# The gate of differential attention: a Silu on ScalarE, or an exponent on ScalarE with an addition, a reciprocal and a product on VectorE

## The chip, the core and the metric

The kernel runs on one core of a Trainium2 chip. TensorE (PE in the rows) multiplies matrices, VectorE (DVE) and ScalarE (ACT) work elementwise, GpSimd (POOL) helps, SyncE (SP) issues the transfers. The metric is the device time of one execution in microseconds (us), lower is better; the profile is one further execution with the hardware profiler on.

## The reference, cut to what matters

The program is a chain of layers over 512 tokens of width 1024: retention, differential attention, a feed-forward network, a mix of latent attention and a gated delta rule, a second feed-forward network. The change lies in the second layer. There each of 8 heads gives an output of 512 tokens by 128 numbers, and a gate of the same shape, projected from the layer's input, multiplies it:

```python
sc = jnp.einsum('bqhtd,bkhtd->bhtqk', q_i, kf) * scale
p = jax.nn.softmax(jnp.where(mask, sc, neg), axis=-1)
w = p[:, :, 0] - lam * p[:, :, 1]
...
o = rmsnorm(o, sub_norm_b[j]) * (1.0 - lambda_init)
y = (o * jax.nn.silu(gate)) @ w_out_b[j]
```

`silu(g)` is `g / (1 + exp(-g))`. So 8 chunks of 128 by 512 gate numbers need it, one chunk per head.

## The kernel before, in words

Every engine has its own instruction stream, written out by hand; semaphores order the streams against each other. The stage of the change is one loop of steps `s`, written once per engine. A step handles one item, which is 128 queries of one head (32 items, 4 per head; item b of a head sees 128(b+1) keys). One item passes through the engines over several steps:

- PE, step s: the two score products of item s into PSUM (these wait for the exponents of item s-2), then one eighth of a gate chunk (three products of 512 columns), then the transposes of the weights of item s-2, another eighth of the gate chunk, and the product of item s-3 with the values. Line 2287 and line 2298 call `gate_step`. The gate chunks have a single PSUM bank (`DIFF_GATE_BANKS = [4]`), so the first product of chunk c+1, at step 4c+4, waits for `gate_free`, that is until VectorE has taken chunk c out of that bank.
- DVE, step s: the negated maximum of the scores of item s (line 1539); at steps 4, 8, ... the gate chunk times the inverse norm from PSUM into one of two buffers `SG` (line 1546, this frees the bank); then for item s-1 the reciprocal of the sums (line 1555, two columns), the coefficient (line 1558) and the difference of the two softmax maps `DW` (line 1564). At step 4h+7 comes the scaling of a head's output out of PSUM (line 1571), at 4h+8 its sums of squares (1576, 1578), at 4h+9 the normalisation (1582), at 4c+11 the product with the gate into `TMP` (line 1590), at 4c+12 the low part `DYL` (line 1595).
- ACT, step s: two exponents of item s with their sums (line 1056), at steps 0, 9, 17 and 25 the high part of a weight unit (`hi`, line 881), the copy of the transposed weights of item s-2 out of PSUM (line 1068), copies and squares of heads (1073, 1079, 1087). At steps 8, 16, 24 and 32 it applies Silu to two gate chunks (line 1083).
- POOL: at the same four steps the low part of the weight unit (line 747), which waits for the high part, and an inverse root per head (line 796).

Exp and Silu lie in different tables of ScalarE; where the stream goes from one to the other the build places a table load. Exp is used in every step, Silu at four steps in pairs, so that two chunks share a change of tables. The functions Copy and Square need none. After the loop PE projects the gated heads (line 2314, `k_ready=(yl_done, 16)`: product k waits for the low part of head k; the last head is turned between the first 42 products and the rest), and the feed-forward network follows; its own Silu stands on line 1114.

The lines of the gate before:

```python
if s >= 8 and s % 8 == 0 and s // 8 <= j_diff_gate.units:
    for c in (s // 4 - 2, s // 4 - 1):
        act.wait_ge(gate_free, GATE0 + c + 1)
        nc.scalar.activation(SG[:, c % 2, 0:SEQ], SG[:, c % 2, 0:SEQ], ACT.Silu).then_inc(silu_done, 1)
```

Of the kernel before, what the change touches and what calls it, by code (L numbers as in the profile page):

```python
# [6 lines left out]
ALU = mybir.AluOpType  # L7
ACT = mybir.ActivationFunctionType
AX = mybir.AxisListType
P = 128  # L10
D = 1024
KC = D // P
SEQ = 512
# [3 lines left out]
NT = SEQ // P  # L17
EPS = 1e-6
NEG = -float(2.0 ** 100)
HEADS = 8  # L20
# [50 lines left out]
def build(nc, A, out):  # L71
    ctx = ExitStack()
    with ctx:
        def sem(name):
            return ctx.enter_context(nc.semaphore(name))
# [21 lines left out]
        SG = place("sg", [P, 2, TOK], "tmp")  # L97
# [40 lines left out]
        COEF = place("coef", [P, 2], "inv_sum")  # L138
        SSQ = place("ssq", [P, NT], "coef")
        DSQ = place("diff_sq", [P, NT, P], None, over="sq")  # L140
        HH = place("hidden_hi", [P, FFN_PARTS[0], TOK], arena, F32R)
        HL = place("hidden_lo", [P, FFN_PARTS[0], TOK], "hidden_hi", F32R)
        MISC = place("mix_misc", [P, TOK], arena)
# [112 lines left out]
        hh_done, hl_done = sem("hidden_hi_done"), sem("hidden_lo_done")  # L256
        row_half_done = [sem(f"row_half{i}") for i in range(2)]
        sig_done = sem("sigmoid_done")
        s_out = sem("out_stored")
        fill_free = [sem(f"fill_free{i}") for i in range(2)]  # L260
        gate_stored = [sem(f"gate_stored{i}") for i in range(4)]
# [33 lines left out]
        j_diff_gate, j_diff_out = job(4, chunks=0), job(4)  # L295
# [579 lines left out]
        def _(act):  # L875
# [99 lines left out]
            for h in range(HEADS + 2):  # L975
# [5 lines left out]
                for e in range(2):  # L981
                    n = 2 * (h - 2) + e
# [65 lines left out]
            for s in range(ITEMS + HEAD_LAG):  # L1048
                if s < ITEMS:
                    h, b = s // NT, s % NT  # L1050
                    n = P * (b + 1)
                    act.wait_ge(da_max, s + 1)
                    if s >= 2:
                        act.wait_ge(da_w, s - 1)
                    for t in range(2):
                        nc.scalar.activation(DE[:, s % 2, t, 0:n], PS[:, 2 * (s % 2) + t, 0:n], ACT.Exp,
                                             bias=NEGM[:, s % 2, t:t + 1],
                                             accum_out=ESUM[:, s % 2, t:t + 1]).then_inc(da_e, 1)
                if s in (0, 9, 17, 25):
                    hi(j_diff_gate.unit0 + s // 8 + 2)  # L1060
                if ("item", s - 2) in turn_no:
                    g = s - 2
                    no = turn_no["item", g]
                    act.wait_ge(da_t, no + 1)
                    if g >= 2:
                        act.wait_ge(da_pv, g - 1)
                    n = P * (g % NT + 1)
                    nc.scalar.activation(DWT[:, g % 2, 0:n], PS[:, DIFF_TURN_BANK, 0:n], ACT.Copy).then_inc(da_wt, 1)
                if s >= HEAD_LAG and (s - HEAD_LAG) % NT == 0:
                    g = (s - HEAD_LAG) // NT  # L1070
                    no = turn_no["head", g]
                    act.wait_ge(da_t, no + 1)
                    nc.scalar.activation(DQK[:, g, :], PS[:, DIFF_TURN_BANK, :], ACT.Copy).then_inc(da_wt, 1)
                if s >= 7 and (s - 7) % NT == 0 and (s - 7) // NT < HEADS:
                    h = (s - 7) // NT
                    act.wait_ge(da_on, 2 * h + 1)
                    if h:
                        act.wait_ge(da_ve, 2 * h)
                    nc.scalar.activation(DSQ[:, :, :], DON[:, h % 2, :, :], ACT.Square).then_inc(da_sq, 1)
                if s >= 8 and s % 8 == 0 and s // 8 <= j_diff_gate.units:  # L1080
                    for c in (s // 4 - 2, s // 4 - 1):
                        act.wait_ge(gate_free, GATE0 + c + 1)
                        nc.scalar.activation(SG[:, c % 2, 0:SEQ], SG[:, c % 2, 0:SEQ], ACT.Silu).then_inc(silu_done, 1)
                if s >= 11 and (s - 11) % NT == 0 and (s - 11) // NT < HEADS:
                    c = (s - 11) // NT
                    act.wait_ge(y_done, 16 + c + 1)
                    nc.scalar.activation(DYH[:, c, :], TMP[:, c % 2, 0:SEQ], ACT.Copy).then_inc(yh_done, 1)
# [246 lines left out]
        def _(dve):  # L1334
# [198 lines left out]
            for s in range(ITEMS + HEAD_LAG):  # L1533
# [14 lines left out]
                if 1 <= s <= 4 * HEADS:  # L1548
                    g = s - 1
                    h, b = g // NT, g % NT  # L1550
                    n = P * (b + 1)
                    dve.wait_ge(da_e, 2 * g + 2)
                    if b == 0 and h >= 2:
                        dve.wait_ge(da_on, 2 * (h - 1) - 1)
                    nc.vector.reciprocal(RSUM[:, h % 2, b, :], ESUM[:, g % 2, :]).then_inc(da_c, 1)
                    dve.wait_ge(da_c, 2 * g + 1)
                    dve.wait_ge(da_w, g)
                    nc.vector.scalar_tensor_tensor(out=COEF[:, 0:1], in0=ESUM[:, g % 2, 0:1],  # L1558
                                                   scalar=RSUM[:, h % 2, b, 1:2], in1=LAMS[:, 5:6],
                                                   op0=ALU.mult, op1=ALU.mult).then_inc(da_c, 1)  # L1560
                    dve.wait_ge(da_c, 2 * g + 2)
                    if g >= 2:
                        dve.wait_ge(da_t, turn_no["item", g - 2] + 1)
                    nc.vector.scalar_tensor_tensor(out=DW[:, g % 2, 0:n], in0=DE[:, g % 2, 1, 0:n], scalar=COEF[:, 0:1],
                                                   in1=DE[:, g % 2, 0, 0:n], op0=ALU.mult, op1=ALU.add).then_inc(da_w, 1)
                if s >= 7 and (s - 7) % NT == 0 and (s - 7) // NT < HEADS:
                    h = (s - 7) // NT
                    dve.wait_ge(da_pv, NT * (h + 1))
                    if h >= 2:
                        dve.wait_ge(da_t, turn_no["head", h - 2] + 1)  # L1570
                    nc.vector.tensor_tensor(DON[:, h % 2, :, :], PS[:, 6 + h % 2, :].rearrange("p (t n) -> p t n", t=NT),
                                            RSUM[:, h % 2, :, 0:1].to_broadcast([P, NT, P]), ALU.mult).then_inc(da_on, 1)
# [10 lines left out]
                                            RSTD[:, 0:NT].unsqueeze(2).to_broadcast([P, NT, P]), ALU.mult).then_inc(da_on, 1)  # L1583
                if s >= 11 and (s - 11) % NT == 0 and (s - 11) // NT < HEADS:
                    c = (s - 11) // NT
                    dve.wait_ge(silu_done, 16 + c + 1)
                    dve.wait_ge(da_wt, turn_no["head", c] + 1)
                    if c >= 2:
                        dve.wait_ge(yl_done, 16 + c - 1)
                    nc.vector.scalar_tensor_tensor(out=TMP[:, c % 2, 0:SEQ], in0=DQK[:, c, :], scalar=LAMS[:, 6:7],  # L1590
                                                   in1=SG[:, c % 2, 0:SEQ], op0=ALU.mult, op1=ALU.mult).then_inc(y_done, 1)
# [11 lines left out]
            def ffn_dve(name, number, after):  # L1603
# [3 lines left out]
                for part, (jg, jd) in enumerate(ffns[name]):  # L1607
# [4 lines left out]
                    def body(i, j):  # L1612
                        for m in range(2):
                            slot, uses = chunk_of(jg, i, j, m)
                            dve.wait_ge(done, tick_of(jg, i, j, m))
                            if j % 2 == 0:
                                nc.vector.tensor_tensor(halves(SG[:, m, 0:width]), acc(slot, width), halves(RSTDB[:, 0:width]),  # L1617
                                                        ALU.mult).then_inc(ps_free[slot], 1)
                            else:
                                nc.vector.tensor_tensor(halves(TMP[:, m, 0:width]), halves(SG[:, m, 0:width]),  # L1620
                                                        acc(slot, width), ALU.mult).then_inc(ps_free[slot], 1)
                        for m in range(2):
                            n = h0 + 4 * i + 2 * (j // 2) + m
                            if j % 2 == 0:
                                dve.wait_ge(silu_done, 24 + n + 1)
                                last = nc.vector.tensor_tensor(SG[:, m, 0:width], SG[:, m, 0:width], RSTDB[:, 0:width],
                                                               ALU.mult)
                                last.then_inc(silu_scaled, 1)
                            else:
                                dve.wait_ge(hh_done, n + 1)  # L1630
                                nc.vector.tensor_tensor(HL[:, n - h0, 0:width], TMP[:, m, 0:width],
                                                        HH[:, n - h0, 0:width].bitcast(F32), ALU.subtract).then_inc(hl_done, 1)
                        if j % 2 == 0:
                            dve.wait_ge(silu_scaled, h0 + 4 * i + j + 2)
# [1102 lines left out]
```

## Time and profile before

| What | Value |
|---|---|
| Median of 3 runs | 2179.4 us (2177.9 to 2179.85) |
| Profiled execution, its own time | 2190.0 us |
| Its span, first to last instruction | 2188.0 us |
| TensorE busy, granted clock over the span | 94%, 0.965 |
| VectorE, ScalarE, GpSimd busy | 38%, 34%, 36% |
| The stage of the change | about 610 to 764 us of the span |

The profile is read from the page (shares of the span), the chain of work that ended last (which instruction, followed backwards, held up the end), and the timeline of one engine. In a timeline row stand the start in us, the length in us, engine, line, operation, output<-inputs with their shapes, a count, and in brackets how long the engine stood idle ahead of it and what ended that idleness. The profiled execution is 0.5% longer than the median run.

### The profile page before, as it was taken

What the parts mean: (1) busy time and instruction counts of PE and PEld (TensorE: products, weight loads), DVE (VectorE), ACT (ScalarE), POOL (GpSimd) and SP (SyncE); (2) the same over time, 40 slices, a digit from 0 to 9 for tenths busy, and PEclk for the clock granted to TensorE, in tenths of its full rate; (3) what the DMA queues carried; (4) which work ended last, traced back from release to release, by engine and by line L of the source; (5) the groups of instructions that cost most, each with busy time, mean ns of one, the idle gap of its engine ahead of it and who ended that gap; (6) DMA issues with size and microseconds to landing.
All of it is one profiled execution on the core that took longest, in us unless ns stands there. A gap on an engine that the chain in (4) does not pass through costs nothing.

```text
span 2188.0 us, 31436 instructions
## 1 busy us (share of the span) xinstructions
PE 2067.5 (94%) x13672; PEld 1766.9 (81%) x13672; DVE 821.6 (38%) x1270; ACT 736.6 (34%) x1089; POOL 781.7 (36%) x248
## 2 busy tenths in 40 slices
PE   7999999979988889999999989997998899999998
PEld 6898888859856669999999867896776688888886
DVE  3400675144466544210222142183465454211222
ACT  5332223245645534221223253332222233222222
POOL 4433222444321154334334330134224244434432
PEclk9999999999999989999999999997899999999999
DMA  5222221322310022223223421131013133223222
GB/s 167 97 95 94 73 68 58 96 87 77 97 39 29 31 77 78 78 83 110 78 75 99 108 68 42 46 99 44 21 55 112 40 96 97 92 85 113 94 63 75
DMA packets 170033, 171.48 MB, mean 78 GB/s; under 512 B 16924, under 2 KB 160664, under 8 KB 169896
## 3 DMA queue, kind: packets, MB, share of 16 engines
q1 hardware_dynamic: 168492, 167.25, 24.1%
q8 instruction: 108, 1.77, 0.3%
q10 hardware_dynamic: 1404, 2.23, 0.3%
q14 instruction: 29, 0.24, 0.0%
HBM read 163.17 MB, written 6.29 MB: 77 GB/s over the span
## 4 chain that ended last, share of the span: by engine, by line
PE 87%; DVE 4%; issue 3%; ACT 2%; POOL 2%; DMA 0%; ACTq 0%; SPq 0%; DVEq 0%; POOLq 0%
PE ps L2048 85%; PE ps L2050 2%; POOL w_lo L747 1%; ACT w_hi L881 0%; ACT diag L909 0%; DMA x_rows<-in_x 0%; DVE gdn_x L1917 0%; POOL stat L764 0%; DVE gdn_inv_t L1900 0%; POOL gdn_small L830 0%; POOL gdn_small L828 0%; DVE coef L1558 0%; DVE sg L1546 0%; DVE mla_q L1724 0%; ACT u_hi L935 0%
## 5 line engine op out<-in xcount | busy, mean ns | idle before, releaser
L747 POOL TENSOR_TENSOR w_lo<-w_raw,w_hi 128x2048 fp32r<-128x2048 f32 (+3 forms) x157 | 674.9, 4301 | 954.9 <-ACT w_hi L881 948.6
L2048 PE MATMUL ps<-u_hi,w_hi 128*128 128x512 f32 (+1 forms) x1904 | 596.8, 353 | 37.9 <-DVE sg L1546 12.3
L2048 PE MATMUL ps<-u_lo,w_hi 128*128 128x512 f32 (+1 forms) x1904 | 588.9, 349 | 0.0
L2048 PE MATMUL ps<-u_hi,w_lo 128*128 128x512 f32 (+1 forms) x1904 | 587.9, 349 | 0.0
L2048 PEld LDWEIGHTS ps<-u_hi,w_hi 128*128 128x128 f32 x1904 | 335.9, 193 | 85.3 <-issue 30.8
L2048 PEld LDWEIGHTS ps<-u_hi,w_lo 128*128 128x128 f32 x1904 | 334.8, 192 | 42.1 <-issue 0.9
L2048 PEld LDWEIGHTS ps<-u_lo,w_hi 128*128 128x128 f32 x1904 | 335.2, 192 | 38.9 <-issue 1.2
L881 ACT ACTIVATE w_hi<-w_raw 128x2048 fp32r<-128x2048 f32 (+3 forms) x157 | 279.5, 1782 | 180.7 <-PE ps L2048 171.3
L2048 PE MATMUL ps<-hidden_hi,w_hi 128*128 128x264 f32 (+1 forms) x528 | 141.1, 321 | 0.0
L2048 PE MATMUL ps<-hidden_lo,w_hi 128*128 128x264 f32 (+1 forms) x528 | 141.0, 322 | 0.0
L2048 PE MATMUL ps<-hidden_hi,w_lo 128*128 128x264 f32 (+1 forms) x528 | 140.8, 321 | 0.0
L2048 PE MATMUL ps<-w_lo,u_hi 128*128 128x256 f32 x384 | 107.9, 281 | 0.0
L2048 PE MATMUL ps<-w_hi,u_lo 128*128 128x256 f32 x384 | 107.9, 281 | 0.0
L2048 PE MATMUL ps<-w_hi,u_hi 128*128 128x256 f32 x384 | 107.6, 280 | 0.0
L1643 DVE SCALAR_TENSOR_TENSOR residual<-ps,residual 128x528 f32<-128x528 f32 (+1 forms) x32 | 22.4, 700 | 209.9 <-PE ps L2048 209.9
L1620 DVE TENSOR_TENSOR tmp<-sg,ps 128x528 f32<-128x528 f32 (+1 forms) x44 | 30.5, 696 | 173.9 <-PE ps L2048 173.8
L2048 PEld LDWEIGHTS ps<-hidden_lo,w_hi 128*128 128x128 f32 x528 | 87.7, 188 | 8.0
L2048 PEld LDWEIGHTS ps<-hidden_hi,w_lo 128*128 128x128 f32 x528 | 87.6, 188 | 7.7
L2048 PEld LDWEIGHTS ps<-hidden_hi,w_hi 128*128 128x128 f32 x528 | 87.4, 188 | 7.9
L1617 DVE TENSOR_TENSOR sg<-ps,rstd_row 128x528 f32<-128x528 f32 (+1 forms) x44 | 30.5, 699 | 167.1 <-PE ps L2048 167.0
L1116 ACT ACTIVATE hidden_hi<-tmp 128x528 fp32r<-128x528 f32 (+1 forms) x44 | 28.2, 641 | 177.2 <-DVE tmp L1620 177.2
L1114 ACT ACTIVATE sg<-sg 128x528 f32<-128x528 f32 (+1 forms) x44 | 28.1, 640 | 173.4 <-DVE sg L1617 173.4
(370 smaller groups left out, 2917.1 us busy)
## 6 DMA issues: line engine op xcount, KB each, us to landing
w_raw<-in_w_in_a SPq DMA_DIRECT2D x23, 1024.0 KB, 5.1
w_raw<-in_ffn_w_gate SPq DMA_DIRECT2D x22, 1024.0 KB, 5.3
w_raw<-in_ffn_w_up SPq DMA_DIRECT2D x22, 1024.0 KB, 5.3
w_raw<-in_w_in SPq DMA_DIRECT2D x17, 1024.0 KB, 5.2
w_raw<-in_ffn_w_down SPq DMA_DIRECT2D x16, 768.0 KB, 4.5
w_raw<-in_ffn_w_down SPq DMA_DIRECT2D x16, 640.0 KB, 4.0
w_raw<-in_w_out_a SPq DMA_DIRECT2D x8, 1024.0 KB, 5.1
w_raw<-in_w_kv SPq DMA_DIRECT2D x8, 1024.0 KB, 5.4
```

Of the source, the lines that this page charges most:

```text
L747: pool.tensor_tensor(WL[:, u % RAWS, part], RAW[:, u % RAWS, part], WH[:, u % SPLITS, part].bitcast(F32), ALU.subtract).then_inc(lo_done, 1)
L881: nc.scalar.activation(WH[:, u % SPLITS, part], RAW[:, u % RAWS, part], ACT.Copy).then_inc(hi_done, 1)
L1114: nc.scalar.activation(SG[:, m, 0:width], SG[:, m, 0:width], ACT.Silu).then_inc(silu_done, 1)
L1116: nc.scalar.activation(HH[:, 4 * i + 2 * (j // 2) + m, 0:width], TMP[:, m, 0:width], ACT.Copy).then_inc(hh_done, 1)
L1617: nc.vector.tensor_tensor(halves(SG[:, m, 0:width]), acc(slot, width), halves(RSTDB[:, 0:width]), ALU.mult).then_inc(ps_free[slot], 1)
L1620: nc.vector.tensor_tensor(halves(TMP[:, m, 0:width]), halves(SG[:, m, 0:width]), acc(slot, width), ALU.mult).then_inc(ps_free[slot], 1)
L1643: nc.vector.scalar_tensor_tensor(out=halves(RES[:, k, cols]), in0=acc(slot, width), scalar=0.5, in1=halves(RES[:, k, cols]), op0=ALU.mult, ...
L2048: return nc.tensor.matmul(o, a, b, start=start, stop=stop, **kw)
L2050: return nc.tensor.transpose(o, x, IDENT[0:n, 0:n])
```

## The change

ScalarE computes, one chunk at a time at steps 5, 9, 13, ... (4c+5), the exponent of the negated chunk into a buffer of its own. VectorE, at step 4c+6, adds one, takes the reciprocal in place and multiplies it with the chunk in `SG`, each waiting for the one in front. The two new buffers `GEX` lie over `DIAG` and over `SUMSQ`, which this loop doesn't use. The product with the head waits for the new semaphore `gate_ready` in place of `silu_done`, and the later count of `silu_done` is lowered by the 8 Silus that are gone.

```diff
+        GEX = [place("gate_exp0", [P, SEQ], None, over="diag"), place("gate_exp1", [P, SEQ], None, over="sumsq")]
...
(ScalarE)
-                if s >= 8 and s % 8 == 0 and s // 8 <= j_diff_gate.units:
-                    for c in (s // 4 - 2, s // 4 - 1):
-                        act.wait_ge(gate_free, GATE0 + c + 1)
-                        nc.scalar.activation(SG[:, c % 2, 0:SEQ], SG[:, c % 2, 0:SEQ], ACT.Silu).then_inc(silu_done, 1)
+                if s >= 5 and (s - 5) % NT == 0 and (s - 5) // NT < HEADS:
+                    c = (s - 5) // NT
+                    act.wait_ge(gate_free, GATE0 + c + 1)
+                    if c >= 2:
+                        act.wait_ge(gate_ready, c - 1)
+                    nc.scalar.activation(GEX[c % 2][:, :], SG[:, c % 2, 0:SEQ], ACT.Exp, scale=-1.0).then_inc(gate_exp, 1)
...
(VectorE, behind the difference of item s-1)
+                if s >= 6 and (s - 6) % NT == 0 and (s - 6) // NT < HEADS:
+                    c = (s - 6) // NT
+                    dve.wait_ge(gate_exp, c + 1)
+                    nc.vector.tensor_scalar(GEX[c % 2][:, :], GEX[c % 2][:, :], 1.0, None, ALU.add).then_inc(gate_added, 1)
+                    dve.wait_ge(gate_added, c + 1)
+                    nc.vector.reciprocal(GEX[c % 2][:, :], GEX[c % 2][:, :]).then_inc(gate_inverted, 1)
+                    dve.wait_ge(gate_inverted, c + 1)
+                    nc.vector.tensor_tensor(SG[:, c % 2, 0:SEQ], SG[:, c % 2, 0:SEQ], GEX[c % 2][:, :],
+                                            ALU.mult).then_inc(gate_ready, 1)
...
-                    dve.wait_ge(silu_done, 16 + c + 1)
+                    dve.wait_ge(gate_ready, c + 1)
...
-                                dve.wait_ge(silu_done, 24 + n + 1)
+                                dve.wait_ge(silu_done, 16 + n + 1)
```

## Rows read from the trace of the kernel before

**Rows 1.** The page: shares of the chain that ended last, by engine.
```profile
PE 87%; DVE 4%; issue 3%; ACT 2%; POOL 2%; DMA 0%; ACTq 0%; SPq 0%; DVEq 0%; POOLq 0%
```

**Rows 2.** The chain, 745 to 748 us: start, us, what.
```profile
745.03 1.28 ACT L1083
746.33 1.15 ACT sg L1083 x2
747.48 0.49 ACT diff_wt L1068
```

**Rows 3.** Timeline of ScalarE at step 8 and 9.
```profile
643.25 1.28 ACT L1083 ACT_TABLE_LOAD   x1
...
645.72 1.28 ACT L1056 ACT_TABLE_LOAD   x1
647.01 0.47 ACT L1056 ACTIVATE diff_exp<-ps,neg_max 128x256 f32<-128x256 f32 x1
647.92 1.91 ACT L881 ACTIVATE w_hi<-w_raw 128x2048 fp32r<-128x2048 f32 x1
```

**Rows 4.** Timeline of VectorE: step 6, step 7, and step 15.
```profile
634.80 0.48 DVE L1564 SCALAR_TENSOR_TENSOR diff_w<-diff_exp,coef 128x256 f32<-128x256 f32 x1
637.47 1.23 DVE L1539 TENSOR_REDUCE neg_max<-ps 128x2 f32<-128x1024 f32 x1 [2.18 <-PE ps L2048]
...
672.42 1.22 DVE L1539 TENSOR_REDUCE neg_max<-ps 128x2 f32<-128x1024 f32 x1 [2.73 <-PE ps L2048]
```

**Rows 5.** Timeline of VectorE: steps 9, 10 and 11.
```profile
644.85 0.69 DVE L1539 TENSOR_REDUCE neg_max<-ps 128x2 f32<-128x512 f32 x1 [1.65 <-PE ps L2048]
...
650.05 4.67 DVE L1564 SCALAR_TENSOR_TENSOR diff_w<-diff_exp,coef 128x256 f32<-128x256 f32 x1
654.65 1.21 DVE L1539 TENSOR_REDUCE neg_max<-ps 128x2 f32<-128x1024 f32 x1
```

**Rows 6.** Timeline of GpSimd, step 9.
```profile
649.91 4.54 POOL L747 TENSOR_TENSOR w_lo<-w_raw,w_hi 128x2048 fp32r<-128x2048 f32 x1 [5.62 <-ACT w_hi L881]
```

**Rows 7.** Groups by line and shape, whole span, VectorE: busy us, mean ns.
```profile
L1555 DVE RECIPROCAL inv_sum<-exp_sum 128x2 f32<-128x2 f32 x32 | 4.9, 154 | 0.0
L1799 DVE RECIPROCAL gdn_small<-gdn_small 128x40 f32<-128x40 f32 x1 | 0.4, 403 | 0.0
```

**Rows 8.** Single lines: duration in ns min/median/max, first and last start.
```profile
L1340 DVE COPY sumsq<-sq x8: 417/425/4084, 379.2 to 2133.6; 128x512 f32<-128x512 f32 x6, 128x528 f32<-128x528 f32 x2
L1343 DVE TENSOR_TENSOR sumsq<-sumsq,sq x50: 677/693/4922, 382.9 to 2176.9; 128x512 f32<-128x512 f32 x36, 128x528 f32<-128x528 f32 x14
```

**Rows 9.** Timeline of TensorE: first products behind an idle stretch.
```profile
610.21 0.80 PE L2048 MATMUL ps<-diff_qk 64*128 64x128 f32 x4 [4.73 <-DVE diff_qk L1513]
...
611.50 0.80 PE L2048 MATMUL ps<-u_hi,w_hi 128*128 128x512 f32 x1
...
659.09 0.80 PE L2048 MATMUL ps<-u_hi,w_hi 128*128 128x512 f32 x1 [2.13 <-DVE sg L1546]
...
694.61 0.50 PE L2048 MATMUL ps<-u_hi,w_hi 128*128 128x512 f32 x1 [2.12 <-DVE sg L1546]
```

**Rows 10.** Timeline of VectorE: steps 12, 13 and steps 20, 21.
```profile
658.36 0.68 DVE L1546 TENSOR_TENSOR sg<-ps,rstd_row 128x512 f32<-128x512 f32 x1
...
664.00 0.69 DVE L1539 TENSOR_REDUCE neg_max<-ps 128x2 f32<-128x512 f32 x1 [2.46 <-PE ps L2048]
...
693.87 0.68 DVE L1546 TENSOR_TENSOR sg<-ps,rstd_row 128x512 f32<-128x512 f32 x1
...
698.05 0.69 DVE L1539 TENSOR_REDUCE neg_max<-ps 128x2 f32<-128x512 f32 x1 [0.99 <-PE ps L2048]
```

**Rows 11.** Timeline of TensorE at the stage's end.
```profile
746.03 0.63 PE L2050 MATMUL ps<-ident,diff_w 128*128 128x128 f32 x4 [1.50 <-DVE diff_w L1564]
```

**Rows 12.** Timeline of VectorE at the stage's end.
```profile
748.17 0.69 DVE L1582 TENSOR_TENSOR diff_norm<-diff_norm,rstd 128x512 f32<-128x512 f32 x1 [0.90 <-POOL rstd L796]
...
753.13 0.68 DVE L1595 TENSOR_TENSOR diff_y_lo<-tmp,diff_y_hi 128x512 fp32r<-128x512 f32 x1
```

More of the change, by code:

```diff
@@ L258, in build @@
         sig_done = sem("sigmoid_done")
+        gate_inverted = sem("gate_inverted")
+        gate_exp, gate_added, gate_ready = sem("gate_exp_done"), sem("gate_exp_added"), sem("gate_scaled")
         s_out = sem("out_stored")
```

## The prediction

> **What bounds the kernel now.** I read the page first: the chain that ended last lies on PE for 87% and on VectorE for 4% [rows 1]. Over the whole span, work on VectorE and ScalarE is cheap. So the question is whether this holds inside the stage of differential attention, which is short steps that go round PE, VectorE and ScalarE. There the timelines say no. Once in four steps PE stands idle for about 2 us until VectorE has taken a gate chunk out of its single bank (released by line 1546) [rows 9], and the first reduction of the step ahead of that is what VectorE itself begins with. In the rest of a head the reductions wait for PE, with VectorE idle 2.18 and 2.73 us ahead of the reduction of the head's last item [rows 4]. That idle time is the cover under which new work on VectorE can hide. At step 10 (and 18 and 26, the same pattern) there is none: line 1564, 0.48 us long elsewhere [rows 4], takes 4.67 us, until GpSimd's `w_lo` is through, and the next reduction follows without a gap [rows 5, 6].
>
> The Silus lie in pairs at steps 8, 16, 24 and 32. Each pair has a load of 1.28 us ahead of it, and the first three another behind it [rows 3]. In the chain one such place appears by itself, the last: load 1.28, two Silus 1.15, then the copy that PE waits for [rows 2].
>
> **The change, part by part.**
>
> ScalarE, removed: seven table loads of 1.28 us and four pairs of Silu. Added: eight exponents, about as long as a Silu (0.6 us each); the negation is a scale inside the instruction and needs no table beyond the one that line 1056 uses. They stand behind the copy of an odd step, where ScalarE then waits for the next maximum, so I cost them at nothing. Without that cover each would cost 0.6. One table load comes back in the feed-forward network (line 1114, 1.28 us, once). PE has other PSUM slots to fill there, so I take nothing (bounds 0 and 1.3).
>
> What the removal gives: the maximum of step 9 is ready at 644.85 + 0.69 = 645.54 [rows 5], but its exponents start at 647.01 [rows 3]. That is 1.47 us of delay. PE doesn't feel it directly. But `w_hi` stands behind these exponents, and `w_lo` on GpSimd behind `w_hi`. Without the loads `w_lo` ends at 649.91 + 4.54 - 1.47 = 652.98 [rows 6]. Then lines 1558 and 1564 follow, done at about 653.5 in place of 654.72 (650.05 + 4.67). So VectorE comes free 1.2 us earlier, at steps 10, 18 and 26.
>
> By the Trainium skill (ScalarE: Activation LUTs, "What ACT_TABLE_LOAD costs") a change of tables costs 2.66 us in all, a load of 1283 ns and a drain of about 1380 ns. By that figure the two loads of a pair would hold 2.8 us more and removing them would give some 8 us more over the three places; the trace agrees with the 1.28 but shows no drain, since the exponent starts at 647.01, 0.01 us behind the load that began at 645.72.
>
> VectorE, added: per chunk an addition, a reciprocal and a product, all 128x512, from SBUF to SBUF, in series.
> - Addition with a constant: like the copy of one input of the same size, 0.42 us [rows 8]. Bounds 0.42 and 0.69.
> - Product of two inputs: 0.69 us, as line 1343 [rows 8].
> - Reciprocal: no row has this size. The two sizes there are take 154 ns for 2 columns and 403 ns for 40 [rows 7], so 249 ns for 38 columns, 6.55 ns each. Carried to 512: 403 + 472 x 6.55 = 3.49 us. Bounds: below, 0.69, if it streamed like any other instruction of 512 columns [rows 8]; above, 403 / 40 = 10.1 ns a column with nothing fixed, 5.2 us. I take 3.5, because both rows are of the same instruction and their slope is far from what a streaming one would show.
>
> Together 0.42 + 3.5 + 0.69 = 4.6 us per chunk, 37 us in all, in front of the reduction of the next step. They stand behind line 1564 at step 4c+6.
>
> For the reciprocal the Trainium skill (VectorE: DVE Perf Modes, "First, the fixed hardware budget") says that it is an iterative divide with a repeat count of 8. Read as 8 cycles a column at the page's 0.96 GHz, an estimate from that page, 512 columns take 4.3 us and the sum below becomes 33 in place of 27; the trace's 6.55 ns is 6.3 such cycles.
>
> What of it lies on the path:
> - Step 6 (chunk 0): the idle time of 2.18 covers part, 4.6 - 2.2 = 2.4 us late.
> - Steps 14, 22, 30: 4.6 - 2.7 = 1.9 each, 5.7 together [rows 4].
> - Steps 10, 18, 26: no idle time, but VectorE starts 1.2 earlier. 653.5 + 4.6 = 658.1 against 654.65 [rows 5], so 3.5 each, 10.4 together.
> A late reduction goes on to the path whole: behind it on VectorE stand the coefficient, line 1564, the scaling of the head and then line 1546, for which PE's gate product waits.
> - Step 34 (chunk 7), at the end of the loop. The copy at 747.48 could start when the transposes end, 746.03 + 0.63 = 746.66: 0.8 gained [rows 2, 11]. But line 1582 ends at 748.86, the three instructions follow to 753.5, and lines 1571, 1590, 1576, 1578 and 1595 come behind them, about 3 us of work. The low part of head 6 is ready at about 756.4 against 753.8 [rows 12], 2.6 late. PE has products of six other heads first, so the end lies between -0.8 and +2.6; I take +1.
> Sum so far: 2.4 + 5.7 + 10.4 + 1 = 19.5 us.
>
> PE's clock, the second term. PE's idle time ahead of steps 8, 12, ... 28 grows from about 2 us to between 3.6 and 5.6. Behind an idle stretch of 4.73 us a 512-column product takes 0.80 us in place of 0.50 (TensorE at 1.2 instead of 2.4 GHz); behind 2.13 it took 0.80 once, and behind 2.12 it took 0.50 [rows 9]. What a slow stretch costs: from line 1546 to the next reduction 664.00 - 658.36 = 5.64 us, against 698.05 - 693.87 = 4.18 in the undisturbed head, so 1.5 us [rows 10]. Of the six places one is slow already. I take the other five: 7.5 us. Bounds 0 and about 9, if the end of the loop has one more.
>
> 19.5 + 7.5 = 27 us. The durations come from the profiled execution (2190.0 us, span 2188.0, the remaining 2.0 outside the span). It is 0.5% above the median run of 2179.4. The terms are differences of a few us, so I put them on the median unscaled: 2206.4. No DMA is moved; the queue of SP waits for PE's count of gate products and moves late with it, with the next weights needed late as well.
>
> **The rivals.**
> - *The new work hides, no difference.* If the reciprocal streamed at 0.69 us, the three would take 1.8 us. That is under 2.2 and 2.7, so four chunks cost nothing; three cost 1.8 - 1.15 = 0.65 each; the end gives back up to 0.8; the clock stays. +1.2, 2180.6 us. For it: VectorE is busy 38%. Against it: 6.55 ns a column [rows 7]. Chance 0.05.
> - *Faster: the shorter hold by GpSimd wins.* Place: steps 10, 18, 26, where `w_lo` ends 1.47 earlier, and the copy at 747.48. Price: 3 x 1.47 + 0.8 = 5.2 us, 2174.2. It decides only if VectorE's three instructions take under about 0.3 us there, or don't stand in front of the reduction. For it: the loads are on ScalarE, the last even on the chain [rows 2]. Against it: a product alone takes 0.69. Chance 0.03.
> - *Slower, but without the clock.* As forecast, with PE at full clock throughout: +19.5, 2199. Rows 9 have both outcomes at 2.1 us of idle. Chance 0.15.
> - *Slower, reciprocal nearer its upper bound.* At 5.2 us each of the seven places is later by 1.7, 12 us more: 2218. Chance 0.12.
> - *The loads stay.* If the build still placed a load at the gate's exponent, the 1.2 us at three places are not gained and 0.8 at the end neither: 2211. Chance 0.02; both exponents are the same function.
>
> **How the numbers follow.** The forecast itself, 2206.4, has 0.63. A measurement of this kernel can tell about 0.2%, 4.4 us, from no change. Faster 0.03, same 0.05, slower 0.92. The range goes from 2195 (no loss by the clock, and the covers some 0.5 us larger at each place) to 2217 (reciprocal near its upper bound), which leaves out faster, same and a sliver above, about 0.13.
>
> **What would show it.** Right: reciprocals of 128x512 at 3.5 us on VectorE (0.7 or 5.2 would decide between the cases); addition 0.42, product 0.69; no table load in the loop and one at line 1114 near 860 us; `w_lo` of step 9 begins 3.6 us behind the start of that step's maximum (before: 5.1); reductions of steps 7, 11, 15 directly behind the gate's product with no idle time; PE idle 3.6 to 5.6 us ahead of line 1546's release, products of 0.80 us behind it. Wrong: a reciprocal under 2.5 us, reductions that still wait for PE behind the gate's product, or a stage no longer than before.

## The result, and the profile after

The median of four runs is 2211.3 us against 2179.0 us of four runs of the kernel before: the ratio is 1.0158, 95% interval 1.0118 to 1.0198, so the change costs 25.7 to 43.1 us. In a second measurement it came out at 1.0180 (1.0157 to 1.0203). Forecast were 2206.4 us and a range from 2195 to 2217. The profiled execution has a span of 2220.9 us, 32.9 more than the one of before.

First the page, the line of the engines and the chain by engine (before: VectorE 4% of the chain, [rows 1]):

```profile
PE 2082.5 (94%) x13672; PEld 1779.0 (80%) x13672; DVE 852.3 (38%) x1294; ACT 729.2 (33%) x1083; POOL 782.0 (35%) x248
...
PE 86%; DVE 7%; issue 3%; POOL 2%; ACT 2%; DMA 1%; ACTq 0%; SPq 0%; DVEq 0%; POOLq 0%
```

The busy shares have hardly moved; the chain has, by 3 points of VectorE. Next the stage, from the first maximum to the product of the last head with its gate, in a view by windows (busy time and count of PE, weight loads, DVE, ACT, POOL; then the granted clock, DMA share, GB/s). The kernel before, then the changed one:

```profile
611.68:762.00 150.32, 131.03 (x692) 95.58 (x692) 97.72 (x182) 80.39 (x202) 28.81 (x12) 0.97 0.09 29
```
```profile
613.52:796.77 183.25, 146.87 (x692) 107.83 (x692) 128.66 (x207) 71.69 (x195) 28.89 (x12) 0.83 0.07 24
```

The stage is 32.9 us longer, which is the whole of it: outside it lie 2037.7 us in both (2188.0 - 150.3, 2220.9 - 183.25). That the two agree so well is partly luck. The time outside the stage goes from 2023.8 to 2037.7 us over the eleven profiles of this case, and both of these happen to be at its upper end; so it is the stage that is compared below, kernel by kernel. VectorE has 31 us more to do, ScalarE 9 less, and the granted clock fell from 0.97 to 0.83.

The new work, in groups by line and shape (busy us, mean ns):

```profile
L1576 DVE RECIPROCAL gate_exp<-gate_exp 128x512 f32<-128x512 f32 x8 | 26.8, 3352 | 0.3
...
L1578 DVE TENSOR_TENSOR sg<-sg,gate_exp 128x512 f32<-128x512 f32 x8 | 5.5, 692 | 0.3
...
L1574 DVE TENSOR_SCALAR gate_exp<-gate_exp 128x512 f32<-128x512 f32 x8 | 3.4, 419 | 0.0
```

VectorE stood idle for 0.0 us ahead of the addition, so it never waited for ScalarE's exponent. VectorE's timeline at steps 6 and 7, answering to [rows 4]. The reduction has no idle time in front of it any more:

```profile
636.64 0.48 DVE L1569 SCALAR_TENSOR_TENSOR diff_w<-diff_exp,coef 128x256 f32<-128x256 f32 x1
637.04 0.42 DVE L1574 TENSOR_SCALAR gate_exp<-gate_exp 128x512 f32<-128x512 f32 x1
637.49 3.35 DVE L1576 RECIPROCAL gate_exp<-gate_exp 128x512 f32<-128x512 f32 x1
640.88 0.69 DVE L1578 TENSOR_TENSOR sg<-sg,gate_exp 128x512 f32<-128x512 f32 x1
641.49 1.22 DVE L1544 TENSOR_REDUCE neg_max<-ps 128x2 f32<-128x1024 f32 x1
```

The same at steps 10 and 11, answering to [rows 5]. Now it is the small line 1563 that GpSimd holds, and for 3.25 us instead of 4.67, but the gate's three stand behind it:

```profile
656.23 3.25 DVE L1563 SCALAR_TENSOR_TENSOR coef<-exp_sum,inv_sum,lam_cols 128x1 f32<-128x1 f32 x1
659.52 0.48 DVE L1569 SCALAR_TENSOR_TENSOR diff_w<-diff_exp,coef 128x256 f32<-128x256 f32 x1
659.92 0.42 DVE L1574 TENSOR_SCALAR gate_exp<-gate_exp 128x512 f32<-128x512 f32 x1
660.38 3.35 DVE L1576 RECIPROCAL gate_exp<-gate_exp 128x512 f32<-128x512 f32 x1
663.76 0.69 DVE L1578 TENSOR_TENSOR sg<-sg,gate_exp 128x512 f32<-128x512 f32 x1
664.37 1.22 DVE L1544 TENSOR_REDUCE neg_max<-ps 128x2 f32<-128x1024 f32 x1
```

A restart is called here TensorE's first product behind its wait for the gate bank (released by line 1551, which was line 1546) at steps 8, 12, ... 28, six in all. A restart is slow if the products behind it run at 1.2 GHz, 0.6 to 0.8 us long, in place of 2.4 GHz, 0.4 to 0.5 us. The restarts at steps 8, 12 and 16, answering to [rows 9], have idle time of 3.3 to 6.4 us ahead of them, and the product takes 0.77 to 0.79 us:

```profile
645.37 0.77 PE L2062 MATMUL ps<-u_hi,w_hi 128*128 128x512 f32 x1 [3.31 <-DVE sg L1551]
...
668.82 0.79 PE L2062 MATMUL ps<-u_hi,w_hi 128*128 128x512 f32 x1 [6.36 <-DVE sg L1551]
...
689.54 0.77 PE L2062 MATMUL ps<-u_hi,w_hi 128*128 128x512 f32 x1 [3.41 <-DVE sg L1551]
```

And what that costs, VectorE's timeline from the gate product of step 8 to the next maximum, answering to [rows 10]: 6.75 us, where 4.24 passed before.

```profile
644.54 0.68 DVE L1551 TENSOR_TENSOR sg<-ps,rstd_row 128x512 f32<-128x512 f32 x1
...
651.29 0.69 DVE L1544 TENSOR_REDUCE neg_max<-ps 128x2 f32<-128x512 f32 x1 [4.16 <-PE ps L2062]
```

I took such differences of starts for all heads, of most kernels below. They split a stage almost without rest. "Maximum" is the reduction of the item's maximum, "gate product" line 1551 (in the kernel before 1546), and the columns are named after the experiments of the next section:

| us, summed over the heads | before | changed | fill | no_recip | loads_alone | tanh | quarters |
|---|---|---|---|---|---|---|---|
| maximum of step 4c+6 to that of 4c+7 (7 times) | 35.4 | 52.3 | 52.3 | 35.0 | 31.9 | 33.7 | 40.6 |
| gate product to next maximum (7 times) | 30.9 | 44.0 | 29.4 | 36.4 | 34.0 | 32.4 | 36.1 |
| last maximum to last product with the gate | 21.5 | 22.7 | 22.7 | 20.1 | 20.1 | 20.1 | 22.9 |
| stage | 150.3 | 183.3 | 167.1 | 156.0 | 148.6 | 148.8 | 162.2 |

The first row is VectorE's work, the second TensorE's clock. From before to changed: 16.9 + 13.1 + 1.2, and 1.6 from the maximum of step 21 to that of 22, where TensorE was still at the low clock: 32.8 of 32.9 us.

### The profile page after: what moved, and what is told of

Read it like the earlier page. It is cut to its first block, busy times and chain, and to the rows that moved or that the text cites. A ratio compares the mean times of both kernels' runs of the same rounds, so it can differ in the third digit from the quotient of the medians.

```text
span 2220.9 us, 31460 instructions
## 1 busy us (share of the span) xinstructions
PE 2082.5 (94%) x13672; PEld 1779.0 (80%) x13672; DVE 852.3 (38%) x1294; ACT 729.2 (33%) x1083; POOL 782.0 (35%) x248
## 4 chain that ended last, share of the span: by engine, by line
PE 86%; DVE 7%; issue 3%; POOL 2%; ACT 2%; DMA 1%; ACTq 0%; SPq 0%; DVEq 0%; POOLq 0%
PE ps L2062 83%; PE ps L2064 2%; DVE gate_exp L1576 1%; DVE coef L1563 1%; POOL w_lo L750 1%; DVE neg_max L1544 0%; ACT w_hi L884 0%; ACT diag L912 0%; DMA x_rows<-in_x 0%; DVE gdn_x L1931 0%; POOL stat L767 0%; DVE gdn_inv_t L1914 0%; DVE diff_norm L1585 0%; POOL gdn_small L833 0%; POOL gdn_small L831 0%
## 5 line engine op out<-in xcount | busy, mean ns | idle before, releaser
L2062 PEld LDWEIGHTS ps<-u_hi,w_hi 128*128 128x128 f32 x1904 | 337.5, 193 | 103.9 <-issue 36.4
```

The costliest lines, as they stand in the source:

```text
L2062: return nc.tensor.matmul(o, a, b, start=start, stop=stop, **kw)
```

## The experiments

**The reciprocal alone taken out.** All else of the change stays; the gate is then multiplied with 1 + exp(-g) and not divided by it.

```diff
-                    nc.vector.reciprocal(GEX[c % 2][:, :], GEX[c % 2][:, :]).then_inc(gate_inverted, 1)
-                    dve.wait_ge(gate_inverted, c + 1)
```

> The changed kernel with the reciprocal left out (the gate is then multiplied with 1 + exp(-g), so the numbers are not the reference's). Theory A, the length of VectorE's gate work ahead of the next reduction makes the loss, 3.35 us of 4.46 being the reciprocal: 1.1 us are left per chunk, covered by the idle 2.2 and 2.7 us and, at steps 10, 18, 26, by the 1.2 us that GpSimd's earlier end gives. Expected 2174 to 2181 us, TensorE at full clock in the stage. Rival B, the finer order itself (a wait per chunk, single exponents, eight times round three engines) makes the loss: 2195 us or more.

Each ratio below is to the kernel before on the same chip. Measured: 2183.9 us (ratio 1.0022, interval 1.0012 to 1.0033). Of the change's 39 us on that chip (ratio 1.0180) some 34 are gone, so rival B falls. It lies over theory A's 2181, though. By the table VectorE's row is level with before (35.0 and 35.4), as expected of 1.1 us of work against 1.2 us won, and the end gives 1.4; but the clock's row is 5.5 above it: four of six restarts were slow in this profile, behind idle stretches of 1.8 to 3.2 us. Another 1.7 us lie between the maxima of steps 29 and 30, behind the slow restart of step 28. TensorE at full clock throughout, as expected, was not met.

**The table loads alone taken out.** The kernel before with the function changed, and the sign by its scale; the gate is then another function.

```diff
-                        nc.scalar.activation(SG[:, c % 2, 0:SEQ], SG[:, c % 2, 0:SEQ], ACT.Silu).then_inc(silu_done, 1)
+                        nc.scalar.activation(SG[:, c % 2, 0:SEQ], SG[:, c % 2, 0:SEQ], ACT.Exp, scale=-1.0).then_inc(silu_done, 1)
```

> The kernel before with Exp in place of Silu on the same places in pairs (the gate's function is then another one, so the numbers are not the reference's): only the table loads go. Theory A: 1.2 us each at steps 10, 18, 26, since GpSimd's hold on VectorE ends earlier, and 0.8 at the end: about 4.4 us faster, 2174 to 2176. Rival, the loads were hidden everywhere: 2179, no difference. Second rival, each load also drains the engine by more than its 1.28 us: 8 us or more faster.

Measured: 2180.2 us (ratio 1.0004, interval 0.9981 to 1.0027): the runs alone say "no difference". The trace says more. This is VectorE at steps 10 and 11 of this kernel:

```profile
649.88 3.25 DVE L1558 SCALAR_TENSOR_TENSOR coef<-exp_sum,inv_sum,lam_cols 128x1 f32<-128x1 f32 x1
653.17 0.48 DVE L1564 SCALAR_TENSOR_TENSOR diff_w<-diff_exp,coef 128x256 f32<-128x256 f32 x1
653.57 1.22 DVE L1539 TENSOR_REDUCE neg_max<-ps 128x2 f32<-128x1024 f32 x1
```

The maximum of step 11 comes 4.75 us behind that of step 10, against 5.92 before [rows 5]: 1.17 us at each of the three places, as the first theory has it and far from the 8 us of a drain. But three of its restarts were slow, against one before, which gave 3.1 us back in this profile. What it is worth in the median stays inside the interval. (The profiled run, 2174.1 us, is one of the three fastest of ten, so the trace doesn't show what lengthened the others.)

**The change once more.**

> The changed kernel once more, on the same chip as the three others: 2205 to 2223 us. Its own runs spread over 15 us. If the spread comes from how many of TensorE's restarts fall to 1.2 GHz, the mean granted clock of a run goes with its time.

Measured: 2218.5 us (2214.7 to 2222.5), ratio 1.0180. With all eight runs of the change: at a mean granted clock of 0.953 or 0.954 they took 2221.5 to 2223.1 us, at 0.957 or 0.958 2214.1 to 2215.4, at 0.961 to 0.963 2207.8 to 2208.5. Time and clock go together. Its six restarts were all slow (6.7 to 6.9 us to the next maximum). Its stage:

```profile
612.08:794.79 182.71, 146.12 (x692) 107.01 (x692) 128.74 (x207) 71.58 (x195) 28.89 (x12) 0.83 0.07 24
```

The restarts of this stage, which the expectation took for the cause of the spread, don't set the two profiled runs of the change apart. They are 8.3 us apart (2220.9 and 2212.6), but their stages only 0.5; 7.8 us lie outside the stage.

**TensorE kept busy in the change.** Products that nobody reads, before the wait for the gate bank; VectorE's stream is untouched.

```diff
+                    if s >= 8 and s % 4 == 0:
+                        for _ in range(32 if s % 8 == 4 else 16):
+                            mm(PS[:, 6 + (s // 4 - 1) % 2, P:SEQ], UH[:, 0, META:META + P], UH[:, 0, META:META + 3 * P])
                     gate_step(j_diff_gate, s // 4, 2 * (s % 4), DIFF_GATE_BANKS, GATE0)
```

> The changed kernel, but TensorE multiplies in its idle time ahead of the gate bank: 16 or 32 products of 384 columns that nobody reads, at steps 8, 16, 24 and 12, 20, 28 (2.8 and 5.6 us at full clock). VectorE's work stays as it is. Theory A with the clock as a second term: the slow stretches behind these steps (14.8 us in the profiled run of the change, by the time from the gate's product to the next reduction) go: 2195 to 2203 us. Rival, the clock is without effect because VectorE bounds the stage: 2207 to 2215, as the change. If the products themselves last too long: more than the change.

Measured: 2197.1 us against 2183.8 of before on that chip, ratio 1.0065 (1.0031 to 1.0099). TensorE at step 12 of this kernel, and the window of its stage:

```profile
659.12 5.82 PE L2062 MATMUL ps<-u_hi 128*128 128x384 f32 x32
665.55 0.51 PE L2062 MATMUL ps<-u_hi,w_hi 128*128 128x512 f32 x1 [0.61 <-DVE sg L1551]
```
```profile
612.77:779.90 167.13, 155.57 (x836) 119.74 (x836) 128.78 (x206) 71.60 (x195) 28.91 (x12) 0.98 0.08 26
```

The stage goes from 182.7 us (the change once more) to 167.1 with 144 more products in it. The row of VectorE's work is the same 52.3, the row of the clock falls to 29.4, with all restarts at full clock. The fairest comparison is with the kernel before and fill, an experiment further down, whose restarts are all at full clock too:

```profile
611.40:759.37 147.97, 138.46 (x740) 102.22 (x740) 97.85 (x182) 80.48 (x202) 28.86 (x12) 0.98 0.09 29
```

So VectorE's work makes 167.13 - 147.97 = 19.2 us of the stage's loss (16.9 in the first row, 2.2 at the end), and the clock the other 13.7 of 32.9. This is the pair that separates the two terms.

**The reciprocal in four parts**, of 128 columns, at steps 4c+6, 4c+8, 4c+9 and 4c+10.

```diff
+                for q, late in enumerate((0, 2, 3, 4)):
+                    if s >= 6 + late and (s - 6 - late) % NT == 0 and (s - 6 - late) // NT < HEADS:
...
+                        part = slice(P * q, P * (q + 1))
+                        nc.vector.reciprocal(GEX[c % 2][:, part], GEX[c % 2][:, part]).then_inc(gate_inverted, 1)
```

> The changed kernel with the reciprocal cut in four parts of 128 columns, at steps 4c+6, 4c+8, 4c+9 and 4c+10; addition at 4c+6, product at 4c+10. VectorE's work is the same in sum plus three instructions' fixed parts. Theory A: each part (about 0.9 us) is covered by VectorE's idle time ahead of a reduction, but at steps 10, 18, 26 two parts and the product meet (2.9 us less the 1.2 us won): 5 us or so, 2181 to 2188. Rival, what counts is the sum of VectorE's work in the loop: 2207 or more, as the change.

Measured: 2195.8 us, ratio 1.0057 (1.0033 to 1.0081). More work on VectorE than the change has (a part takes 937 ns, four 3.75 us), and two thirds of the loss are gone: it isn't the sum that counts. The row of VectorE's work is 5.2 us over before, nearly all at steps 10, 18 and 26 (7.6 against 5.9), as expected; the clock adds 5.2 (the idle time ahead of steps 12, 20 and 28 is 4.8 us, against 2.1) and the end 1.4, which were not expected, so the time lies over the expected 2188.

**Silu by way of the hyperbolic tangent.** No reciprocal is needed: g/2 (1 + tanh(g/2)).

```diff
-                    nc.scalar.activation(GEX[c % 2][:, :], SG[:, c % 2, 0:SEQ], ACT.Exp, scale=-1.0).then_inc(gate_exp, 1)
+                    nc.scalar.activation(GEX[c % 2][:, :], SG[:, c % 2, 0:SEQ], ACT.Tanh, scale=0.5).then_inc(gate_exp, 1)
...
+                    nc.vector.scalar_tensor_tensor(out=SG[:, c % 2, 0:SEQ], in0=GEX[c % 2][:, :], scalar=1.0,
+                                                   in1=SG[:, c % 2, 0:SEQ], op0=ALU.add, op1=ALU.mult).then_inc(gate_ready, 1)
...
-            nc.vector.tensor_scalar(LAMS[:, 6:7], GAINS[:, SUB_ROW:SUB_ROW + 1], 1.0 - LAMBDA_INIT, None,
+            nc.vector.tensor_scalar(LAMS[:, 6:7], GAINS[:, SUB_ROW:SUB_ROW + 1], 0.5 * (1.0 - LAMBDA_INIT), None,
```

> Silu as g/2 * (1 + tanh(g/2)): ScalarE gives the hyperbolic tangent per chunk at the places of the change, VectorE one scalar_tensor_tensor of about 0.75 us, the half lies in the column that multiplies the head. If Tanh lies in the table that Exp has loaded, no loads are in the loop. Theory A: VectorE's work of 0.75 us is covered everywhere, so the gain of the loads stays: 2174 to 2177. If Tanh needs loads of its own, they come twice per chunk, 16 loads of 1.28 us: 2185 or more. Rival B (the finer order costs): 2190 or more.

Measured: 2186.3 us (2175.0 to 2193.1), ratio 1.0027 (1.0009 to 1.0044). The group of the new instruction:

```profile
L1574 DVE SCALAR_TENSOR_TENSOR sg<-gate_exp,sg 128x512 f32<-128x512 f32 x8 | 5.5, 684 | 0.0
```

No load stands in the loop: Tanh lies in the table of Exp. (The Trainium skill, ScalarE: Activation LUTs, "Table sets: the hidden batching unit", lists tanh with exp; by that rule, the trace agrees.) The work on VectorE is covered, its row is 1.7 us below before. Its median is nevertheless 0.3% slower than before, and the interval leaves out 1: this expectation was missed, as only two runs of ten came out at 2174 to 2177. Why isn't shown: the profiled run is the fastest of the ten. Idle stretches of 2.5 us stand ahead of steps 12, 20 and 28, where before had 2.1, and its runs go from a clock of 0.963 to 0.972.

**The tangent kernel with 8 products that nobody reads** (1.4 us) at each of the six waits, and, later and on one chip, the same once more beside **the kernel before with these 8 products.** Both have this edit:

```diff
+                    if s >= 8 and s % 4 == 0:
+                        for _ in range(8 if s % 8 == 4 else 8):
+                            mm(PS[:, 6 + (s // 4 - 1) % 2, P:SEQ], UH[:, 0, META:META + P], UH[:, 0, META:META + 3 * P])
```

> The tangent kernel with 8 products of 384 columns (1.4 us) in TensorE's idle time ahead of the gate bank at steps 8, 12, ... 28. If short idle stretches of about 2 us make slow stretches now and then (one of six in the profile of before), up to 1.5 to 3 us go against the tangent kernel; rival, nothing changes by over 0.1%.

> The kernel before with the same 8 products of 384 columns in TensorE's idle time ahead of the gate bank as the tangent kernel with fill. If the gain of that one (ratio 0.996) comes from the clock alone: the same here, 2171 to 2176 us by the scale of the median before. If it is the sum of the clock and of the loads and VectorE's shorter hold: stage about 148.9 us against 147.8 there, and about 3 us slower than it in the median.

> The tangent kernel with fill again, on the chip of the kernel before with fill: a stage of 147.8 us, faster than the kernel before by 0.1 to 0.6%, and faster than the kernel before with fill by about 3 us (three times 0.6 us at steps 10, 18, 26 and 1.4 us at the end).

Measured: 2174.0 us, ratio 0.9962 (0.9936 to 0.9988); again 2176.4 us, ratio 0.9980 (0.9964 to 0.9995); the kernel before with fill 2177.6 us, ratio 0.9990 (0.9977 to 1.0002). The restarts are at full clock in all three profiles, the stages last 147.8, 145.9 and 148.0 us. So the tangent kernel with fill is faster than the kernel before, by 0.2 to 0.4%. How much of it is the fill alone stays open, as the interval of the kernel before with fill takes in 1. The difference between the two with fill is about 1 us in the medians, less than the 3 that I expected and inside the intervals; in the stage it is 2.1 us by the second profile, of which 3 x 0.57 come from steps 10, 18 and 26 and only 0.3 from the end. By the first it is only 0.2, as there the first four maxima of the stage lie 1.9 us further apart.

## Why the prediction was right or wrong, point by point

- *The bound.* Inside the stage the first reduction behind the gate's work sets the pace: shown by the missing idle time in front of it, by the reciprocal taken out and by its four parts.
- *Reciprocal.* Forecast 3.49 us from 2 and 40 columns, measured 3.35; the slope between 128 and 512 columns is (3352 - 937) / 384 = 6.3 ns against the 6.55 taken. Addition 0.42 and product 0.69 as forecast. The 8 cycles a column that I read into the Trainium skill (VectorE: DVE Perf Modes, "First, the fixed hardware budget") gave 4.3 us; the measurement decides, it is 6 cycles by the page's 0.96 GHz. That the sum by 4.3 us, 33, lies next to the measured 32.9 is chance: it would have put on VectorE what was the clock.
- *Step by step.* Forecast 2.4 + 5.7 + 10.4 = 18.5 us late, measured 16.9: 2.2 at step 6, 1.6 each at steps 14, 22 and 30, 3.3 each at steps 10, 18 and 26. Of the difference 1.1 is the shorter work (4.45 us from the addition to the reduction in place of 4.6, seven times), the rest rounding.
- *The loads.* VectorE comes free 1.2 us earlier at three places: 1.17 measured with the loads alone taken out. In the change `w_lo` of step 9 begins 3.6 us behind the start of that step's maximum (654.91 - 651.29), as forecast. No drain: by the 2.66 us for a change of tables of the Trainium skill (ScalarE: Activation LUTs, "What ACT_TABLE_LOAD costs") it would have been over twice as much, an estimate. The load that moved to line 1119 at 870 us costs nothing that can be seen; the distance of the two kernels is 33 us ahead of it and at the end.
- *The end of the loop.* +1 forecast, +1.2 measured, and this agreement is luck. The kernel before had a slow stretch there, by which its end was 21.5 us long in place of the 20.4 that it takes with fill; its four transposes show it, 1.06 us against 0.60 with fill:

```profile
749.88 1.06 PE L2050 MATMUL ps<-ident,diff_norm 128*128 128x128 f32 x4
```

  Against 20.4 the change costs 2.2 us, close to the upper bound of 2.6. The loads are worth 0.3 there (20.1 without them), not 0.8.
- *The clock.* This term was mis-sized. Forecast were 7.5 us, five stretches at 1.5; the profiled run lost 14.7. All six places were slow, as taken, but each cost 2.5 to 2.7 us (only the one at step 24 1.6). The 1.5 came from the one slow stretch of before, which lasted 3.3 us. Behind the long idle time of the change four of the six last 5.5 to 6.0 us, nearly to the next maximum, the one of step 20 lasts 9.4 and passes it, and the one of step 24, which costs least, lasts 3.3. So the sum, 27, fell short of the profile's 32.9 and of the median's 32.3.
- *The range.* It held, partly by luck. Its upper end stood for a reciprocal near 5.2 us, which did not come; the clock's 14.7 is outside the bounds that it was given, 0 and about 9, and VectorE's work came out 1.6 short. In the second measurement the change's median is 2218.5 us (before: 2180.6), just above the range.
- *The rivals.* Hidden work, the shorter hold as a gain, and the reciprocal near its upper bound are ruled out by the rows above; so are the loads that stay, as ScalarE has no load inside the stage of the change. "Without the clock" would have been 19.5; with fill on both sides it is 19.2.

## What to carry to other kernels

A small share of busy time says nothing about a stage in which engines take turns: look for the idle time ahead of the very instruction that the new work precedes, and charge what exceeds it. Then charge TensorE's idle time a second time, for the clock, and take that price from the longest idle stretches that the trace has. The kernel before had one of 4.73 us, ahead of the products at 610.21 us [rows 9]; the first product at full clock behind it is this one:

```profile
615.38 0.51 PE L2048 MATMUL ps<-u_hi,w_hi 128*128 128x512 f32 x1
```

By it a slow stretch lasts about 4.8 us and not 3.3. An estimate in proportion, made afterwards, 1.5 x 4.8 / 3.3 = 2.2 us at each of six places less the 1.5 that before has already, gives 11.6 us for the term, nearer to 14.7 than 7.5. Before exchanging a function for simpler ones because of a table, look for an identity inside the loaded table, and for the price of a reciprocal; the identity here paid only together with products that fill TensorE's idle time. Not tried was the simplest remedy, the gate's three instructions behind the next maximum in place of in front of it.

## What the runs showed of the hardware

- A reciprocal on VectorE costs 155, 403, 937 and 3352 ns for 2, 40, 128 and 512 columns: about 6.3 ns a column, where an addition of 512 takes 419 ns.
- While GpSimd runs `w_lo`, VectorE's instruction with two SBUF inputs waits to its end (3.25 us for one column), but the reciprocal of two columns right in front of it doesn't (0.15 us). The changed kernel at step 10:

```profile
654.91 4.56 POOL L750 TENSOR_TENSOR w_lo<-w_raw,w_hi 128x2048 fp32r<-128x2048 f32 x1 [6.69 <-ACT w_hi L884]
656.04 0.15 DVE L1560 RECIPROCAL inv_sum<-exp_sum 128x2 f32<-128x2 f32 x1
```

  One SBUF input is no protection, though: in the kernel before a copy, elsewhere 0.42 us long [rows 8], took 4.08 us beside `w_lo`:

```profile
765.30 9.36 POOL L747 TENSOR_TENSOR w_lo<-w_raw,w_hi 128x2048 fp32r<-128x2048 f32 x2 [10.62 <-ACT w_hi L881]
766.10 4.08 DVE L1340 COPY sumsq<-sq 128x512 f32<-128x512 f32 x1 [1.96 <-ACT sq L895]
```

  By the Trainium skill (SBUF — State Buffer, "SBUF: two separate sides") an instruction of GpSimd that starts first has the shared pair of ports for its whole length, against instructions of VectorE with two SBUF inputs and against those in a two-port mode. For two inputs, the trace agrees; that the copy ran in such a mode no row says.
- TensorE behind an idle stretch, over the restarts of the stage. After 3.3 to 6.4 us, 12 of 12 in the two profiles of the change were followed by a slow stretch (at the lower of its two clocks, 1.2 GHz), and 3 of 3 after 4.8 us with the reciprocal in four parts. After 1.2 to 3.2 us, some were: 1 of 6 before, 2 of 6 with the tangent, 3 of 6 without loads, 4 of 6 without the reciprocal (3.2 us being the longest), 1 of 3 with the four parts. After less than 1 us, in the four profiles with fill, none of 24. What decides between 1.2 and 3.2 us stays open; the length alone doesn't, as 1.8 us came out both ways. A kernel's own runs spread with the clock, 2173.8 to 2195.9 us for the kernel before, and such a spread can hide gains of some 4 us; in the two profiles of the change it lay outside this stage.
